# Attention heads over both token tiles at once, with outputs turned in the bank

## The edit

For MLA, DSA and cross a step is one head with both token tiles. Scores of both tiles lie side by side in one bank. VectorE multiplies the exponentials by the reciprocal sums before TensorE turns them. The value product takes the values as the stationary operand, so its result has features on the partitions and 256 tokens along them. ScalarE copies it to the high half and VectorE subtracts for the low half, straight from the bank. `mixed`, `o_x` and their turning are gone; MLA's halves go to a buffer `mixedT`. The fills change, and cross is written out by hand with units between its heads. The band attention of the first block keeps its steps under new function names.

```diff
-        mixed = sbuf("mixed", [P, TT, MIX], F32, scope)
+        mixedT = sbuf("mixedT", [P, 8, 2, TOK], F32R, scope)
-        a2_s, a2_p, a2_pT, a2_small = softmax_buffers(scope, "a2_", TOK)
+        a2_s = sbuf("a2_s", [P, 2, 3 * P], F32, scope)
+        a2_p = sbuf("a2_p", [P, 2, 3 * P], F32, scope)
...
+MLA_FILL = (3, 3, 3, 3, 3, 3, 2, 2, 2, 2, 2)
+DSA_FILL = (1, 1, 1, 1, 1, 1, 1, 1, 1, 1, 2)
...
# TensorE
+            def head_scores(family, h):
...
+                elif h >= 2:
+                    e.wait_ge(s[f"{family}_soft"], 2 * (h - 1))
+                for t in range(TT):
+                    out, tokens = bank[:, head_rows(family, t)], slice(t * P, (t + 1) * P)
...
+            def head_turn(family, h):
+                p = head_buffers(family, h)[1]
+                e.wait_ge(s[f"{family}_scaled"], 2 * (h + 1))
...
+            def head_product(family, h):
...
+                e.matmul(bank[:, 0:TOK], head_values(family, h, 0), pT[:, 0:TOK], start=True, stop=False,
+                         skip_group_check=True)
+                if family == "cross":
+                    last = e.matmul(bank[:, 0:TOK], head_values(family, h, 1), pT[:, TOK:2 * TOK], start=False, stop=True,
+                                    skip_group_check=True)
+                else:
+                    last = e.matmul(bank[:, P:TOK], head_values(family, h, 1), pT[:, TOK:TOK + P], start=False, stop=True,
+                                    skip_group_check=True)
             def attend(family, fill):
+                for step in range(11):
+                    if step >= 3:
+                        head_product(family, step - 3)
+                    if 2 <= step < 10:
+                        head_turn(family, step - 2)
+                    if step < 8:
+                        head_scores(family, step)
                     units(fill[step])
...
-            attend("mla", (1, 2, 1, 2, 1, 2, 1, 2, 1, 1, 1, 2, 1, 2, 1, 1, 1, 2, 1, 2))
-            units(1)
-            e.wait_ge(s["mla_valued"], 16)
-            turn("mixed", mixed, 0, 4)
-            attend("dsa", (1, 1, 0, 0, 1, 0, 1, 1, 0, 1, 1, 0, 1, 1, 0, 1, 1, 0, 1, 1))
-            units(1)
-            e.wait_ge(s["dsa_valued"], 16)
-            turn("mixed", mixed, 4, 4)
-            units(2 + 6)
+            attend("mla", MLA_FILL)
+            units(1)
+            e.wait_ge(s["mla_lo"], 8)
+            e.wait_ge(s["roped"], ROPED0["k_d"] + 12)
+            turn_tiles("k_d", staging, 8)
+            units(1)
+            attend("dsa", DSA_FILL)
+            units(8)
...
-            attend("cross", (3, 3, 2, 0, 0, 0, 0, 0, 0, 0, 0, 0))
-            e.wait_ge(s["cross_valued"], 8)
-            turn("ox", o_x, 0, 2)
-            units(2)
+            head_scores("cross", 0)
+            units(3)
+            head_scores("cross", 1)
+            units(2)
+            head_turn("cross", 0)
+            head_scores("cross", 2)
+            units(2)
+            head_turn("cross", 1)
+            head_scores("cross", 3)
+            units(2)
+            head_product("cross", 0)
+            head_product("cross", 1)
+            head_turn("cross", 2)
+            head_product("cross", 2)
+            head_turn("cross", 3)
+            units(1)
+            head_product("cross", 3)
# ScalarE
+            def head_hi(family, h):
+                e.wait_ge(s[f"{family}_mixed"], h + 1)
+                e.activation(head_out(family, h)[:, 0, :], values_bank(family, h)[:, 0:TOK],
+                             ACT.Copy).then_inc(s[f"{family}_hi"], 1)
# VectorE
+            def head_scale(family, h):
+                _, p, _, small = head_buffers(family, h)
+                e.wait_ge(s[f"{family}_exped"], 2 * (h + 1))
+                e.reciprocal(small[:, 4:4 + TT], small[:, 2:2 + TT]).then_inc(s[f"{family}_total"], 1)
+                e.wait_ge(s[f"{family}_total"], h + 1)
+                for t in range(TT):
+                    keys = head_rows(family, t)
+                    e.tensor_scalar(p[:, keys], p[:, keys], small[:, 4 + t:5 + t], None,
+                                    ALU.mult).then_inc(s[f"{family}_scaled"], 1)
+
+            def head_lo(family, h):
+                hi, lo = (head_out(family, h)[:, n, :] for n in range(2))
+                e.wait_ge(s[f"{family}_hi"], h + 1)
+                e.tensor_tensor(lo, values_bank(family, h)[:, 0:TOK], hi.bitcast(F32),
+                                ALU.subtract).then_inc(s[f"{family}_lo"], 1)
```

More of the change, by code:

```diff
@@ L71 @@
     "up2_rowed", "prod2", "act_hi2_done", "act_lo2_done",
-] + [f"{family}_{event}" for family in ("band", "mla", "dsa", "cross")
-     for event in ("scored", "soft", "exped", "total", "turned", "pT", "mixed", "valued")]
+] + [f"band_{event}" for event in ("scored", "soft", "exped", "total", "turned", "pT", "mixed", "valued")
+     ] + [f"{family}_{event}" for family in ("mla", "dsa", "cross")
+          for event in ("scored", "soft", "exped", "total", "scaled", "turned", "pT", "mixed", "hi", "lo")]
 def columns_of(table):
@@ L150 @@
           "down2_0", "down2_1", "down2_2", "down2_3")
-TURNED0 = {"attn": 0, "y1": 8, "ffn": 16, "mix": 24, "ckv": 32, "cq": 33, "mixed": 35, "mem": 43, "cross": 51,
-           "ox": 59, "mlp": 61}
+TURNED0 = {"attn": 0, "y1": 8, "ffn": 16, "mix": 24, "ckv": 32, "cq": 33, "mem": 35, "cross": 43,
+           "mlp": 51}
 TILED0 = {"k_idx": 0, "k_r": 1, "q_idx": 2, "q_r": 6, "q_d": 8, "k_d": 12}
@@ L400, in act_slot @@
             return act_hi[:, n, a:a + 2, :], act_lo[:, n, a:a + 2, :]
[L403 to L426, removed]
+        def band_values(i, k):
+            h = i // 2
+            return v1[:, k, 1536 + h * HD:1536 + (h + 1) * HD]
@@ new lines, in band_out, with second_at, head_rows, head_buffers @@
+        def band_out(i):
+            h, t = i // 2, i % 2
+            return y1[:, t, 1536 + h * HD:1536 + (h + 1) * HD]
+        def second_at(family):
+            return TOK if family == "cross" else P
+        def head_rows(family, t):
+            a = second_at(family)
+            return slice(0, a) if t == 0 else slice(a, a + TOK)
+        def head_buffers(family, h):
+            s_, p_, pT_, small_ = (None, a3_p, a3_pT, a3_small) if family == "cross" else (a2_s, a2_p, a2_pT, a2_small)
+            return (None if s_ is None else s_[:, h % 2]), p_[:, h % 2], pT_[:, h % 2], small_[:, h % 4]
@@ L434, in tensor_program, with values_bank @@
+        def values_bank(family, h):
+            return banks[(7, 4, 5, 7)[h]] if family == "cross" else banks[7]
         def tensor_program(e):
@@ L445, in input_landed @@
                     burst = {"qk": "attn", "o_early": "y1", "o_late": "y1", "gate": "ffn", "tail": "mix",
-                             "q_nope": "cq", "k_nope": "ckv", "out_early": "mixed", "out_late": "mixed", "kx": "mem",
-                             "qx": "cross", "ox": "ox", "up2": "mlp"}.get(g.stage)
+                             "q_nope": "cq", "k_nope": "ckv", "kx": "mem", "qx": "cross", "up2": "mlp"}.get(g.stage)
+                    heads = {"out_early": ("mla_lo", 0), "out_late": ("dsa_lo", 8), "ox": ("cross_lo", 0)}.get(g.stage)
+                    if heads:
+                        e.wait_ge(s[heads[0]], kt + 1 - heads[1])
                     if burst:
@@ L629, in sb_values, with band_scores @@
                          start=False, stop=True).then_inc(s["sb_mixed"], 1)
-            def scores(family, i):
+            def band_scores(i):
                 h, t = i // 2, i % 2
-                W, bank = head_width(family, t), banks[4 + i % 2]
+                W, bank = token_tile(t)[0], banks[4 + i % 2]
                 rows = slice(64 * (h % 2), 64 * (h % 2) + 64)
-                tokens = slice(t * P, (t + 1) * P)
                 if i >= 2:
[L637 to L658, removed]
-                else:
[L660 to L671, removed]
+                    e.wait_ge(s["band_soft"], 3 * (i - 2) + 1)
+                else:
+                    e.wait_ge(s["turned_lo"], 2 * (TURNED0["y1"] + 6))
+                e.wait_ge(s["rowed"], max(row_count["qk", 24 + h // 2], row_count["qk", 28 + h // 2]))
@@ L672, in turn_weights, with band_turn @@
+                e.matmul(bank[:, 0:W], qkT[rows, 24 + h // 2, t * P:(t + 1) * P], qkT[rows, 28 + h // 2, 0:W],
+                         start=True, stop=True).then_inc(s["band_scored"], 1)
+            def band_turn(i):
+                W, p = token_tile(i % 2)[0], a1_p[:, i % 3, :]
+                e.wait_ge(s["band_total"], 2 * i + 1)
                 if i:
-                    e.wait_ge(s[f"{family}_pT"], i)
-                elif family == "dsa":
-                    e.wait_ge(s["turned_lo"], 2 * (TURNED0["mixed"] + 4))
+                    e.wait_ge(s["band_pT"], i)
@@ L676, in turn_weights @@
                 for k in range(W // P):
                     last = e.transpose(banks[6][:, k * P:(k + 1) * P], p[:, k * P:(k + 1) * P], const("ident"))
-                last.then_inc(s[f"{family}_turned"], 1)
```

(227 more changed lines are left out.)

171 lines of the change are left out of this document (85 added, 86 removed).

## What the kernel has to compute

```python
# MLA: allowed = key_chunk[None, :] <= query_chunk[:, None]
sc = (einsum('bqhd,bkhd->bhqk', qn, k_nope) + einsum('bqhr,bkr->bhqk', qr, k_rope)) * scale
p = softmax(where(allowed, sc, -inf))
mla = einsum('bhqk,bkhd->bqhd', p, v)
# DSA: the same over the keys that an index selected
sc = einsum('bqhd,bqnhd->bhqn', qb, k_sel) * DSA_HEAD_DIM ** -0.5
dsa = einsum('bhqn,bqnhd->bqhd', softmax(where(sel_ok, sc, -inf)), v_sel)
x = x + concat([mla, dsa]) @ w_out
# cross
p = softmax(einsum('bshd,bmhd->bhsm', q, k) * X_HEAD_DIM ** -0.5)
x = x + einsum('bhsm,bmhd->bshd', p, v).reshape(b, s, 512) @ w_o_cross
```

## The kernel as it stood

| what | value |
|---|---|
| time, median of 3 | 2410.36 us (2410.36 to 2411.93) |
| profiled execution | 2412.81 us, span 2411.0 us |
| TensorE (PE) busy | 2385.6 us, 99% |
| VectorE (DVE) busy | 1567.6 us, 65% |
| ScalarE (ACT) busy | 1245.3 us, 52% |
| MLA heads, 1365:1470 us | PE busy 104.33 of 105.00, DVE 44.91, ACT 52.05 |
| DSA heads, 1470:1530 us | PE busy 57.99 of 60.00, DVE 31.66, ACT 35.35 |
| chain that ended last | PE 95%, DVE 2%, ACT 1%, issue 1% |

### Profiler output for the unedited kernel

One profiled execution on the slowest core, in us unless ns is written; L12 is line 12 of the kernel. 1 busy time (PEld: TensorE's weight loads), 2 busy tenths in 40 slices (PEclk: granted clock), 3 DMA queues, 4 the chain that ended last, 5 costly groups with the idle time before them and its releaser, 6 DMA issues.

```text
span 2411.0 us, 32038 instructions
## 1 busy us (share of the span) xinstructions
PE 2385.6 (99%) x12314; PEld 2018.5 (84%) x12314; DVE 1567.6 (65%) x2447; ACT 1245.3 (52%) x1955; POOL 5.2 (0%) x12
## 2 busy tenths in 40 slices
PE   8999999999999999999999999999999999999998
PEld 7888877888888888888887878887888888888887
DVE  5786777777777657755668545664766557556555
ACT  5566556655555435544656555655544444444443
POOL 0000000000000000000000000000000000000000
PEclk9999999999999999999999999999999999999999
DMA  6544344555555665465564544554565665666664
GB/s 236 185 156 161 129 157 148 164 195 176 208 177 184 207 192 184 175 227 191 166 204 148 176 131 134 189 184 123 175 195 189 193 191 183 200 183 195 210 193 153
DMA packets 119783, 432.13 MB, mean 179 GB/s; under 512 B 13472, under 2 KB 13744, under 8 KB 119120
## 3 DMA queue, kind: packets, MB, share of 16 engines
q1 hardware_dynamic: 118080, 424.10, 54.8%
q0 software_dynamic: 976, 5.39, 0.6%
q10 hardware_dynamic: 576, 0.60, 0.1%
HBM read 427.93 MB, written 2.11 MB: 178 GB/s over the span
## 4 chain that ended last, share of the span: by engine, by line
PE 95%; DVE 2%; ACT 1%; issue 1%; DMA 0%; SPq 0%; DVEq 0%; ACTq 0%
PE bank L475 29%; PE bank L481 15%; PE bank L461 15%; PE bank L463 15%; PE bank L462 15%; PE bank L693 1%; PE bank L520 1%; DVE lo_w L1325 1%; DVE xT L1468 1%; PE bank L677 0%; DMA raw_w<-in_w_qk 0%; PE bank L564 0%; PE bank L645 0%; PE bank L654 0%; PE bank L602 0%
## 5 line engine op out<-in xcount | busy, mean ns | idle before, releaser
L1325 DVE TENSOR_TENSOR lo_w<-raw_w,hi_w 128x1024 fp32r<-128x1024 f32 x804 | 965.2, 1218 | 601.5 <-ACT hi_w L884 600.9
L884 ACT ACTIVATE hi_w<-raw_w 128x1024 fp32r<-128x1024 f32 x804 | 832.2, 1052 | 581.1 <-PE bank L463 396.8
L475 PE MATMUL bank<-xT,hi_w 128*128 128x512 f32 x3008 | 758.1, 394 | 0.6 <-DVE xT L1468 0.6
L475 PEld LDWEIGHTS bank<-xT,hi_w 128*128 128x128 f32 x3008 | 542.6, 189 | 99.1 <-issue 1.3
L481 PEld LDWEIGHTS bank<-xT,lo_w 128*128 128x128 f32 x3008 | 410.3, 190 | 29.5
L481 PE MATMUL bank<-xT,lo_w 128*128 128x256 f32 x3008 | 419.3, 282 | 0.0
L461 PE MATMUL bank<-hi_w,act_hi 128*128 128x512 f32 x864 | 336.4, 389 | 0.0
L462 PE MATMUL bank<-lo_w,act_hi 128*128 128x512 f32 x864 | 336.2, 389 | 0.0
L463 PE MATMUL bank<-hi_w,act_lo 128*128 128x512 f32 x864 | 336.1, 389 | 0.0
L461 PE MATMUL bank<-hi_w,xT 128*128 128x512 f32 (+1 forms) x736 | 294.5, 400 | 2.2 <-DVE xT L1468 2.1
L463 PE MATMUL bank<-hi_w,xT 128*128 128x512 f32 (+1 forms) x736 | 286.9, 390 | 0.0
(11 more groups left out here) (315 smaller groups left out, 1549.8 us busy)
## 6 DMA issues: line engine op xcount, KB each, us to landing
raw_w<-in_w_up SPq DMA_DIRECT2D x216, 512.0 KB, 4.2
raw_w<-in_w_down SPq DMA_DIRECT2D x216, 512.0 KB, 4.1
raw_w<-in_w_gate SPq DMA_DIRECT2D x88, 512.0 KB, 4.0
raw_w<-in_w_in SPq DMA_DIRECT2D x72, 512.0 KB, 3.6
raw_w<-in_w_qk SPq DMA_DIRECT2D x64, 512.0 KB, 3.6
raw_w<-in_w_v SPq DMA_DIRECT2D x32, 512.0 KB, 4.0
raw_w<-in_w_o SPq DMA_DIRECT2D x32, 512.0 KB, 3.5
raw_w<-in_w_out SPq DMA_DIRECT2D x32, 512.0 KB, 3.6
```

Of the source, the lines that this page charges most:

```text
L475: e.matmul(pair[c][:, :], hi_w[:, slot, at:at + P], both[:, kt].rearrange("p h t -> p (h t)"), start=(kt == 0), stop=False, skip_group_che ...
L884: e.activation(hi_w[:, u % SPLIT_SLOTS, 0:unit_cols[u]], raw_w[:, u % RAW_SLOTS, 0:unit_cols[u]], ACT.Copy).then_inc(s["w_hi"], 1)
L1325: e.tensor_tensor(lo, raw_w[:, u % RAW_SLOTS, 0:unit_cols[u]], hi.bitcast(F32), ALU.subtract).then_inc(s["w_lo"], 1)
```

## A guess before measuring

TensorE, busy 99% of the span, was taken to bound the kernel. Savings of 3.8 + 1.8 + 2.4 + 2 + 1 + 1.2 = 12.2 us gave 2398.5 us, from 2394 to 2404 us in 8 of 10 cases.

## On the chip

Change in run time: -0.18%.

The changed kernel takes 2406.41 us (median of 16 runs, 2406.26 to 2408.04) against 2410.42 us (16 runs, 2410.24 to 2412.77). The ratio is 0.9982, 95% interval 0.9976 to 0.9989: 4.0 us faster. The forecast was 2398.5 us, range 2394 to 2404, so the side is right and the size is three times too large. Beside the runs further down the kernel before took 2410.61 or 2410.46 us, so differences between kernels of separate rounds are good to about 0.2 us.

The account below looks back on a forecast made before the run.

Parts of the forecast that it names:

- Cheaper products: Value products of 16 heads and cross: three calls a head become one wide and one narrow, saving 2.4 us.
- Cheaper returns to weight units: MLA and DSA: returning from a head's block costs about 0.2 us; some 33 blocks become 22, saving 2 us.
- Transposes: Attention outputs: removing 32 transposes of `mixed` saves 3.8 us, and 8 of `o_x` 1.8 us.
- Idle time: MLA and DSA: TensorE's idle time, 2.7 us in 1365:1530, should shrink by 1 us.
- The clock: Cross: units between heads mostly end the clock loss, 2 us, or 1.2 us net of the part in `o_x`.
- The two-step distance between scores and their turn in DSA: DSA: despite VectorE's added scaling and splits, a TensorE step of about 5 us leaves two steps between them.
- The waits in cross: Cross: idle time, 3.2 of 32 us, stays; third product awaits ScalarE's copy, second ox unit the last split.
- the rival of long chains at every head: 16 heads: longer chains, two score buffers for three; 1 us wait each gives 2414 us. Chance of slower 0.03.

## Looking back

### Why the prediction was wrong

**The main cause of the measured gain.** The change took some 9.4 us of work and waits away from TensorE and added 5.4 us of new waits; the difference is the 4.0 us. TensorE no longer turns the attention outputs: with that work put back and nothing waiting for it, the kernel took 2409.96 against 2406.41 us, so it is worth 3.55 us. Waits around these blocks and inside the old steps went too, some 5.9 us: this is the remainder, 4.0 + 4.2 + 1.2 - 3.55 us, and not a run of its own. The traces name some 5 us of it (below, at idle time). The two new waits come from the order of the units of weight matmuls: 4.2 us where x is turned for the MLP (with one unit more ahead of it the kernel took 2402.2 us) and 1.2 us at MLA's entry (with one unit moved between the turning of `q_d` and the first scores, and likewise in each MLA step, it took 2405.2 us). No run had both mended; that they add up is an assumption.

**Where the forecast 12.2 us failed: a new wait I did not look for.** I read what the change does to heads and never counted its units. They are one fewer, and the turning of x, which the change does not touch, then ran into VectorE's adds four times, 0.79 to 1.23 us each, 4.2 us in the run that mends it. Of the terms that made the forecast too high this is the largest, and the whole of it lay in the diff: two lists of fills to be summed. The 1.2 us at MLA's entry was missed in the same way.

**The side was right in part by luck.** Five errors made the forecast too high: 5.4 us of new waits, 2.4 us for cheaper products, 2 us for cheaper returns, 1.2 us for the clock and 2 us too much for the transposes. One made it too low: I put 1 us on waits that go, and it was some 5.9 us. Without these unforeseen 4.9 us the rest, 3.55 + 1 - 5.4 us, would have made the kernel 0.9 us slower.

**Cheaper products, 2.4 us: nothing.** I priced a narrow call at busy time over count, 0.36 us, and a wide one at 0.6 us. Busy time holds the modelled tail of the last matmul of each block, so groups in small blocks look dear. By starts, a record of 128 columns takes 0.11 us and one of 256 takes 0.215 us; a head's products take 0.66 us in three calls and in two, and the changed kernel with three calls took 2406.3 us. The Trainium skill, in "TensorE: Matmul & The Clock Gate", section "Wait — 56ns, not 53.3ns?", also prices matmuls by start to start, at full clock in proportion to the columns plus about 2.5 ns; the proportion agrees with this trace, while each float32 record here takes twice its figure.

**Cheaper returns to weight units, 2 us: nothing.** I took 0.2 us for each return from a head's block to weight matmuls, since the first weight matmul behind cross scores held TensorE 0.42 us and the next 0.23 us. But its start, at 1639.33, was recorded 0.25 us after that of the two score records, which need 2 x 0.215 us:

```profile
1639.08 0.59 PE L663 MATMUL bank<-kxT,qxT 128*128 128x256 f32 x2
```

It was waiting for them: from 1639.08 to 1639.75 there are 0.67 us for 0.43 + 0.23 us of work. Six more such returns in MLA added nothing.

**Transposes, 5.6 us: too high, and worth their pace only where nothing hides them.** Forty at 0.109 us are 4.4 us. I used busy times again, and the 1.8 us of `o_x` was measured largely at half clock. Put back into the changed kernel, 32 cost 3.55 us, and the eight of cross vanished in a wait. Whether this work counts depends on what follows. With twelve of the sixteen transposes of the first block left out of the old kernel, the next unit began at the same time, since it waited for the first pair's copy and split; its wait grew from 0.46 to 1.77 us. The change takes the work and the wait together.

**Idle time, 1 us: too low where it was hidden, and misjudged where it was new.** The old cross steps started every 1.44 us:

```profile
1654.93 0.71 PE L693 MATMUL bank<-v_x,a_pT 128*128 128x128 f32 x4
...
1656.37 0.71 PE L693 MATMUL bank<-v_x,a_pT 128*128 128x128 f32 x4
...
1662.15 0.71 PE L693 MATMUL bank<-v_x,a_pT 128*128 128x128 f32 x4 [0.51 <-ACT a_pT L1090]
...
1663.59 0.71 PE L693 MATMUL bank<-v_x,a_pT 128*128 128x128 f32 x4 [0.51 <-ACT a_pT L1090]
```

The records of a step with scores need 4 x 0.111 + 2 x 0.109 + 2 x 0.215 = 1.09 us. The missing 0.35 us is a wait under the modelled ends of the matmuls, shown as no idle time. Three of the last steps have no scores and 0.66 us of work at the same 1.44 us, so they lack 0.78 us, of which the trace shows 0.51 us. Over seven steps this is an estimated 3.7 us; with the 1.3 us around the turning of `o_x` (0.46 + 0.83, the latter at half clock) cross waited some 5 us, and it waits 2.6 us in the changed kernel: 2.4 us less.

That is not owed to the units between its heads, for with cross dense at its end the changed kernel, with one unit more ahead of the MLP turning in both, took 2402.05 against 2402.22 us. The DSA heads took 17.2 us beside their units in the old kernel (14 units in 1471.77:1527.03) and take 15.9 us now (11 units in 1469.52:1515.33) for the same columns, although 1.6 us of new waits are among them: 1.3 us less. The first turning block stood still for 0.63 us (2.37 us for 1.74 us of work), and the turning of `k_d`, which now stands free of MLA's steps, for 1 us. Together these are 5.3 us. Against them stands a new wait of 0.5 us for `lo_w` ahead of cross, so some 5 of the 5.9 us are named and the rest stays open.

**The clock, 1.2 us: real in the trace, absent from the median.** The profiled execution of the kernel before ran at half clock for 6.8 us in cross and took 2412.81 us; most of its executions do not, and the median is 2410.4 us. The warning stood in the table that I copied: the profiled time lay 2.4 us above the median. The kernel before had a mean clock of 0.998 in 4 of 26 runs. The Trainium skill, in "TensorE: Matmul & The Clock Gate", section "What's actually happening", says that the number of cold matmuls at the start of one and the same kernel varies from run to run; here it is a fall in mid-kernel that differs between executions. Whether units between the cross heads keep the clock up stays open: dense cross had 0.999 in all five of its runs, too few to tell.

**What held.** TensorE bounds the stage, and only its work and waits counted: VectorE's busy time rose by 8.7 us (1567.6 to 1576.3), and of its new work TensorE waited only for splits, 1.6 us in DSA and 1.0 us in cross. The two-step distance between scores and their turn in DSA sufficed; what DSA does wait for, before the sixth and the seventh of its eight products, is VectorE's split of the previous output in the single bank. The waits in cross stayed about as forecast, 2.6 us, two of the three those that were named, and the rival of long chains at every head did not come.

### What to carry to other kernels

When a change rewrites how background work is spread between foreground steps, sum the fills on both sides of the diff and look up what stood one unit behind its producer: code that the change does not touch may lose its slack. Price matmuls by start to start within a block, never by busy time over count, and compare the profiled execution's time with the median before using anything that only that execution may have had. Removing work in front of a wait brings nothing until the wait goes too; find out which of the two ends the block.

### What the runs showed of the hardware that I had not expected

A fall of TensorE's clock can differ between executions of one kernel. With one more unit ahead of the MLP turning the changed kernel had 2 of 5 runs at a mean of 0.998, 1.2 to 1.6 us longer than the others, and its profiled one shows the fall at MLA's entry, where TensorE waits 0.84 us (the clock in the third column from the end):

```profile
1355.00:1375.00 20.00, 19.16 (x85) 15.18 (x84) 8.64 (x16) 9.53 (x14) 0.00 (x0) 0.91 0.42 134
```

The changed kernel itself has the same wait and had 0.998 in 1 of 16 runs. The kernel with a unit in the place of that wait had none in ten runs. That the wait brings the fall is not shown by these counts.

Score matmuls that alternate between 128 and 64 rows are dearer than their columns. In the changed kernel the 256-wide calls of an MLA head start at

```profile
1407.92 0.70 PE L708 MATMUL bank<-k_nT,q_nT 128*128 128x256 f32 x2
1408.55 0.70 PE L710 MATMUL bank<-krT,q_rT 64*128 64x256 f32 x2
1409.17 0.53 PE L477 MATMUL bank<-hi_w,xT 128*128 128x512 f32 x1
```

so two records of 128 rows take 0.63 us here and the two of 64 rows behind them 0.62 us, where two of 128 rows and 256 columns take 0.43 us in the value products of cross. Why was not tried.
